# Index scores of two key blocks set side by side between projection chunks, in a two-layer encoder step

### Which function is being tuned?

```python
D_MODEL, SEQ, DEPTH, DEC_SEQ, PAST_LEN = 2048, 512, 2, 64, 256
N_IDX_HEADS, IDX_DIM, LRU_BLOCKS = 16, 64, 8

h, gate = modulate(x, c, g_n, w_a, b_a)
xa, za, qb, kb, vb, zb, qc, kc, vc, zc, qi, ki, wi = project(h, w_i)   # jnp.dot(h, w_in), split
qi = rope_partial(split_heads(qi, N_IDX_HEADS), pos)
ki = rope_partial(ki[:, :, None], pos)[:, :, 0]

# rglru: two gates from the convolved input, one 128x128 block per 128 channels
r = sigmoid(einsum('btgi,gij->btgj', xb, w_rg) + b_rg)
i = sigmoid(einsum('btgi,gij->btgj', xb, w_ig) + b_ig)

# dsa_attend: index scores
sc = jnp.einsum('thd,sd->ths', qi, ki).astype(jnp.float32) * IDX_DIM ** -0.5
score = jnp.einsum('ths,th->ts', jax.nn.relu(sc), w.astype(jnp.float32))
score = jnp.where(adm, score, NEG)
vals, idx = lax.top_k(score, topk)
```

### What was edited?

On TensorE, the scores of key blocks three and four stand together behind the second chunk of a tile, and those of one and two behind the fourth; before, one block stood behind each chunk. The gates of a recurrent block stand behind the second chunk instead of the first, directly ahead of the `late` step. ScalarE's list is put in the same order. On VectorE the rotation of a query tile goes ahead of adding the third and fourth block of the tile before.

```diff
 # TensorE
                 def query_tile(q, b, use):
-                    chunks(QI + q, b, use, (0,))
+                    chunks(QI + q, b, use, (0, 1))
                     score(q - 2, 3)
-                    chunks(QI + q, b, use, (1,))
                     score(q - 2, 4)
                     late(q - 2, b)
                     hold(pe, late_read, LATE_AT[l] + q - 2 + l)
                     swap(QI - 1 + q, 1 - b, swap_i[:, :], qi_raw, P)
-                    chunks(QI + q, b, use, (2,))
+                    chunks(QI + q, b, use, (2, 3))
                     score(q - 1, 1)
-                    chunks(QI + q, b, use, (3,))
                     score(q - 1, 2)
...
                     if g == 2 and LATE[l] == AT:
                         hold(pe, late_read, LATE_AT[l] + AT + l + 1)
-                    chunks(LRU + 2 * g, 1, g + 4, (0,))
+                    chunks(LRU + 2 * g, 1, g + 4, (0, 1))
                     gates(g - 1)
-                    chunks(LRU + 2 * g, 1, g + 4, (1,))
                     late(6 + 2 * g, 1)
...
 # ScalarE
                 def query_tile(q, b):
-                    upper(QI + 1 + q, (0,))
+                    upper(QI + 1 + q, (0, 1))
                     relus(q - 2, 3)
-                    upper(QI + 1 + q, (1,))
                     relus(q - 2, 4)
-                    upper(QI + 1 + q, (2,))
+                    upper(QI + 1 + q, (2, 3))
+                    take_query(q, b)
                     relus(q - 1, 1)
-                    upper(QI + 1 + q, (3,))
-                    take_query(q, b)
                     relus(q - 1, 2)
...
 # VectorE
                 for q in range(2, 8):
                     take_rows(q, (q + 1) % 2)
+                    query(q, (q + 1) % 2)
                     add_scores(q - 1, 3)
                     add_scores(q - 1, 4)
-                    query(q, (q + 1) % 2)
                     add_scores(q, 1)
                     add_scores(q, 2)
```

More of the change, by code:

```diff
@@ L844, in recurrent_block @@
                     if first:
-                        chunks(LRU, 1, 4, (0,))
+                        chunks(LRU, 1, 4, (0, 1))
                         score(6, 3)
-                        chunks(LRU, 1, 4, (1,))
                         score(6, 4)
@@ L851, in recurrent_block @@
                         swap(QI + 7, 0, swap_i[:, :], qi_raw, P)
-                        chunks(LRU, 1, 4, (2,))
+                        chunks(LRU, 1, 4, (2, 3))
                         score(7, 1)
-                        chunks(LRU, 1, 4, (3,))
                         score(7, 2)
-                        chunks(LRU + 1, 0, 5, (0,))
+                        chunks(LRU + 1, 0, 5, (0, 1))
                         score(7, 3)
-                        chunks(LRU + 1, 0, 5, (1,))
                         score(7, 4)
@@ L1271, in recurrent_block @@
                     if first:
-                        upper(LRU + 1, (0,))
+                        upper(LRU + 1, (0, 1))
                         relus(6, 3)
-                        upper(LRU + 1, (1,))
                         relus(6, 4)
-                        upper(LRU + 1, (2,))
+                        upper(LRU + 1, (2, 3))
+                        take_input(0)
                         relus(7, 1)
-                        upper(LRU + 1, (3,))
-                        take_input(0)
                         relus(7, 2)
-                        upper(LRU + 2, (0,))
+                        upper(LRU + 2, (0, 1))
                         relus(7, 3)
-                        upper(LRU + 2, (1,))
                         relus(7, 4)
```

### What did one profiled run look like?

The page is one execution under the profiler, slowest core; times in us unless marked ns, Lnnn a source line. Parts: engine busy times, 40 slices in busy tenths (PEclk is TensorE's granted clock), DMA queues, the critical chain, the costliest instruction groups (busy, mean ns, idle before and its releaser), DMA issues.

```text
span 2429.9 us, 47057 instructions
## 1 busy us (share of the span) xinstructions
PE 2327.0 (96%) x18307; PEld 2162.6 (89%) x18307; DVE 995.8 (41%) x1898; ACT 818.4 (34%) x1560; POOL 818.8 (34%) x620
## 2 busy tenths in 40 slices
PE   7799999999999999989987999999999999998997
PEld 4378899999999998979986888999999999988997
DVE  4454466663111223451128546776411123354113
ACT  2233343343333333332222333445333333333221
POOL 0232233333333333344424323343433333344441
PEclk9899999999999999989998999999999999999998
DMA  8975566664333333224423553333333333223443
GB/s 298 378 247 163 161 189 193 210 207 114 92 91 89 83 81 79 71 84 143 128 87 98 160 161 103 81 83 83 100 89 91 92 81 80 73 73 106 131 130 132
DMA packets 442882, 312.15 MB, mean 128 GB/s; under 512 B 21304, under 2 KB 413376, under 8 KB 441480
## 3 DMA queue, kind: packets, MB, share of 16 engines
q1 hardware_dynamic: 414480, 283.17, 39.9%
q10 hardware_dynamic: 28216, 26.39, 3.5%
HBM read 280.81 MB, written 30.92 MB: 128 GB/s over the span
## 4 chain that ended last, share of the span: by engine, by line
PE 90%; DVE 4%; DMA 3%; DVEq 1%; ACTq 1%; issue 0%; ACT 0%; SPq 0%
PE proj L641 24%; PE proj L643 23%; PE proj L647 23%; DMA work<-in_w_ada 3%; PE proj L710 2%; PE misc L756 2%; PE misc L917 2%; PE misc L890 2%; PE proj L741 2%; PE misc L837 1%; PE misc L899 1%; DVE act_lo L1483 1%; PE misc L594 1%; PE proj L721 1%; PE proj L567 1%; PE proj L693 1%
## 5 line engine op out<-in xcount | busy, mean ns | idle before, releaser
L641 PE MATMUL proj<-act_hi,w_hi 128*128 128x288 f32 x4288 | 1217.1, 299 | 0.0
L517 POOL TENSOR_TENSOR w_lo<-raw,w_hi 128x512 fp32r<-128x512 f32 x560 | 737.4, 1318 | 1384.6 <-ACT w_hi L1114 1323.7
L643 PE MATMUL proj<-act_lo,w_hi 128*128 128x288 f32 x4288 | 1196.0, 294 | 0.0
L647 PE MATMUL proj<-act_hi,w_lo 128*128 128x288 f32 x4288 | 912.8, 294 | 0.0
L641 PEld LDWEIGHTS proj<-act_hi,w_hi 128*128 128x128 f32 x4288 | 805.6, 188 | 37.3 <-issue 33.8
L643 PEld LDWEIGHTS proj<-act_lo,w_hi 128*128 128x128 f32 x4288 | 806.4, 188 | 2.7
L647 PEld LDWEIGHTS proj<-act_hi,w_lo 128*128 128x128 f32 x4288 | 687.0, 188 | 0.0
L1114 ACT ACTIVATE w_hi<-raw 128x512 fp32r<-128x512 f32 x536 | 337.7, 632 | 1036.2 <-PE proj L647 1023.9
L1486 DVE SCALAR_TENSOR_TENSOR acc<-work,kw_tok,acc 128x256 f32<-128x256 f32 (+3 forms) x128 | 101.3, 798 | 119.7 <-ACT work L1196 112.9
L1486 DVE SCALAR_TENSOR_TENSOR xy<-misc,hg,xy 128x512 f32<-128x512 f32 (+1 forms) x32 | 16.6, 517 | 245.0 <-PE misc L917 244.5
L1486 DVE SCALAR_TENSOR_TENSOR xy<-proj,mod,lb 128x288 f32 (+5 forms) x66 | 23.5, 412 | 177.3 <-PE proj L647 170.6
(11 more groups left out here) (230 smaller groups left out, 2315.4 us busy)
## 6 DMA issues: line engine op xcount, KB each, us to landing
raw<-in_w_in SPq DMA_DIRECT2D x448, 256.0 KB, 2.9
xy<-in_w_ada SPq DMA_DIRECT2D x64, 1024.0 KB, 7.8
work<-in_w_ada SPq DMA_DIRECT2D x32, 1024.0 KB, 10.7
raw<-in_w_out SPq DMA_DIRECT2D x128, 256.0 KB, 2.8
x_keep<-xy ACTq DMA_DIRECT2D x32, 288.0 KB, 2.6
lb<-x_keep SPq DMA_DIRECT2D x24, 288.0 KB, 3.2
x_keep<-xy ACTq DMA_DIRECT2D x4, 1152.0 KB, 8.3
out_y_prompt<-work SPq DMA_DIRECT2D x4, 1024.0 KB, 4.7
```

Of the source, the lines that this page charges most:

```text
L517: pool.tensor_tensor(w_lo[:, c, :, 0:width], raw[:, c, :, 0:width], w_hi[:, c, :, 0:width].bitcast(F32), ALU.subtract)\
L641: pe.matmul(dst, w_hi[:, c, kk, :], act_hi[:, k, cols], start=(k == 0), stop=False)
L643: pe.matmul(dst, w_hi[:, c, kk, :], act_lo[:, k, cols], start=False, stop=False)
L647: m = pe.matmul(proj[b][:, half, 0:HALF], w_lo[:, c, kk, :], act_hi[:, k, cols], start=False, stop=(k == KT - 1))
```

### How fast was the old version?

| what | before |
|---|---|
| median of 3 runs | 2434.33 us (2432.41 to 2436.16) |
| profiled execution, its own time | 2431.68 us |
| its span | 2429.9 us |
| PE / PEld busy | 2327.0 us (96%) / 2162.6 us (89%) |
| DVE / ACT / POOL busy | 995.8 (41%) / 818.4 (34%) / 818.8 us (34%) |
| chain that ended last | PE 90%, DVE 4%, DMA 3% |
| projection matmuls L641 / L643 / L647, mean of one | 299 / 294 / 294 ns, idle before them 0.0 |
| mean granted TensorE clock, of full speed | 0.978 |

### Faster or slower?

The kernel needs nearly the same time, 0.26% less.

The changed kernel takes 2426.79 us (median of 9 runs, 2425.15 to 2429.14) against 2433.69 us before (9 runs, 2428.09 to 2437.55). The ratio is 0.9974, with a 95% interval from 0.9964 to 0.9984: about 6.9 us faster by the medians, a small difference, but clear of its uncertainty (the interval means 3.9 to 8.8 us). Ratios here are taken over the fast runs alone and can differ a little from the quotient of two medians.

What follows compares the result with a forecast made beforehand. The prediction took TensorE's projection matmuls, busy 96% of the span, to bound the kernel. Joined score pairs (7.7 us) and gates (1.6) summed to 9.3 us, giving 2425.0 us, range 2420.5 to 2430.0.

Steps and rivals of the forecast that it cites:

- What bounds it: Whole kernel: projection matmuls on TensorE, busy 96% of the span, so in the index stage only TensorE's own time counts.
- The edge: Score step between projection chunks: 0.09 us lost going in, 0.11 coming out; 0.20 saved where blocks one and two stand together.
- The sum of the two kinds: Per layer six pairs of blocks one and two (0.40 us each), seven of three and four (0.21): 3.9, over two layers 7.7.
- The gates: Gates directly before the next small step, seven blocks of layer 0, one of layer 1: 8 times 0.2 us, or 1.6.
- The same rule inside the scores: Third and fourth score blocks: together 1.81 us against 1.13 and 0.76 apart, so only about 0.01 saved.
- Unseen waits, the rival: TensorE waiting 0.5 us at each of 26 joints for score banks and buffers: 13 us, about 2438; slower at 0.04.

### Why was the prediction right in its result, and where it missed?

The main cause is TensorE's own time at the edges between projection and score matmuls: what is lost when the engine goes from the matmuls of a weight chunk into a small step of scores, and from there back. The change takes 13 such entries and 13 exits a layer out of the stage where the index scores are made. This stage fell from 141.5 to 138.07 us in both layers, 6.85 us in all, beside the 6.9 (3.9 to 8.8) by which the kernel became faster. With TensorE's list alone changed the stage took 138.1 us and the kernel 2427.2; with ScalarE's and VectorE's lists alone changed the stage took 141.5 us and the kernel 2434.5.

- **What bounds it.** The forecast said that only TensorE's own time counts, as it is busy without a gap in this stage. Right: VectorE's idle time before its adds of the scores went from 119.7 us to 49.3 with the new lists alone and nothing came of it; with TensorE's list alone it rose to 138.8 and nothing was lost. For the same reason the new order of ScalarE's and VectorE's lists, which the forecast held to be what keeps waits away, was not needed.
- **The edge.** The forecast priced a single score step's entry at 0.09 us and its exit at 0.11, and 0.20 more between key blocks one and two. Nearly right: joining blocks one and two alone gave 0.35 us a joint where 0.40 was forecast, joining three and four alone 0.25 where 0.21 was forecast. In both, the two chunks around the step that went take 0.20 us less (6.84 to 6.64 for one and two, 6.64 to 6.44 for three and four), and blocks one and two themselves take 1.28 instead of 1.48. What is left over lies in the pace of the other chunks.
- **The sum of the two kinds, a miss.** The forecast took their gains to add up, 7.7 us over both layers. Each kind joined alone gave 1.75 and 2.08 us a layer, or 3.83, near the 3.9 forecast, but both together gave 3.43, so 6.85 in all. The missing 0.4 lies in the chunks: those of one query tile became 0.26 and 0.15 us shorter with one kind joined, and 0.34 with both, six times a layer, while the score steps add up to 0.01 us. A stretch of projection matmuls runs at one of two close paces, 0.78 or 0.79 us for six, and what stands ahead of it changed which. Why a stretch takes one pace or the other stays open.
- **The gates, the step that failed.** The forecast carried the two edges of the scores over to the gates of the recurrent blocks, eight places at 0.2 us, 1.6 in all. With the gates alone moved the kernel took 2435.7 us against 2433.9 (ratio 1.0002, 0.9992 to 1.0012, which alone would still allow 1.6), and in the rows a place saves 0.01 us. The gates have no edges beside the projection: their first matmul starts at the projection's own spacing (0.13 us), and the chunk behind them loses nothing either. Both use a stationary tile of 128 rows and 128 columns. The one edge is that into the `late` step (128 rows, 2 columns), 0.09 us, and it stays whether a chunk or the gates stand ahead. The kernel before had the gates directly ahead of `late` at one place, with the same 1.07 us from the second gate to `late` as it takes by way of a chunk, the chunk itself left out, so the term could have been read there.
- **The same rule inside the scores.** The forecast read that blocks three and four save almost nothing between them, without a reason. With the fourth block's stationary side widened from 64 to 128 columns (its scores then belong to other queries) the pair fell from 1.75 to 1.60 us and the kernel to 2423.1 us, 3.7 below the changed kernel. So the step from 128 columns to 64 makes that edge. Taken together, these traces show an edge where the shape of the stationary tile changes, and none between gates and projection, which share it and differ in number format.
- **Unseen waits, the rival.** It said that joined pairs might wait for free buffers or the rotated query, up to 13 us. It did not come true: no profile shows TensorE idle before a score, and the joined pairs take the same 1.28 and 1.75 us with either order of the other engines' lists.

The Trainium skill, "TensorEngine Tiling (Array Packing)", section "Key Properties", says that changing the tiling mode, and not merely the tile, drains TensorE. These traces agree in direction: blocks one and two (both 64 rows by 128 columns) stand together without a loss between them, while a stationary tile of 64 by 64 behind one of 64 by 128 costs 0.15 us more than a second one of 64 by 128. That the array drains there is not seen in a trace.

The total, then: 9.3 us forecast, 6.9 measured. Of the 2.4 between them 1.6 is the gates' term and 0.8 the two kinds that don't add up. The forecast time, 2425.0, came closer to the measured 2426.8 than that, by luck: it started from a median of 2434.33 for the kernel before, and nine runs gave 2433.69.

### What carries over to other kernels?

On an engine that is never idle, an order of the work is worth what its edges cost, and these are read from the distances between starts. Small matmul steps with a stationary tile of one shape belong together (0.40 us a joint here in the edges). Joining two of different shapes saves about half of that (0.20), as an edge stays between them, and a step that shares the shape of the main stream has no edge to save. Price each kind of neighbour from rows that show just that pair: an edge carried over from another kind gave here 1.6 us that did not exist. Idle time on an engine off the path (here VectorE's 119.7 us) may fall or rise by tens of us without moving the end.

### What did the runs show of the hardware that was not expected?

- Float32 gate matmuls (stationary tile of 128 by 128, 290 columns) between float32r projection matmuls of the same stationary shape lose nothing at either edge: one starts 0.24 us a record after the other, and the projection goes on at its 0.13. A score step with 64 rows loses 0.09 us going in and 0.11 on the first matmul behind it.
- A stretch of projection matmuls (288 columns, with a weight load each) runs at 0.78 or at 0.79 us for six, at full granted clock and with the same instructions. After at most two dozen matmuls it has settled, and it keeps its pace until the next small step. What ends before it has a part in it: two chunks take 6.44 us after a single block two and 6.52 after the pair; after the swap they take 6.62, or 6.55 with the widened fourth block.
- A wider stationary tile made a step quicker: 1.60 us instead of 1.75 for a pair, though the fourth block's 64 added columns yield nothing that is read.
